# Feed-forward rows normed and turned block by block beside the output products

## The chip, the cores and the metric

The kernel runs on the 8 cores of one Trainium2 chip. Each core works alone on its share (no core talks to another): half of the 128-row blocks of one prompt stream, and four of the 32 running streams. The metric is the time of the slowest core in microseconds (us). The engines are named as in the profile: PE is the matrix engine, PEld its weight loads, ACT the scalar engine, DVE the vector engine, POOL GpSimd; SP only issues DMAs. Each engine runs its own instructions in the order in which they are written, and waits on semaphores.

## The reference, cut to what matters

```python
h   = rmsnorm(x, g_mix)                 # 1024 columns
z   = h @ w_in                          # q, k, v of two kinds of heads, gates; 8 heads each
o_a = DiffAttn(...)                     # chunk-causal, two softmax maps per head, lam
o_r = Retention(...)                    # per-frame causal, decaying state
mix = sigmoid(gate_a) * o_a + sigmoid(gate_r) * o_r
x   = x + mix @ w_o                                             # output products
h   = rmsnorm(x, g_ffn)                                         # feed-forward rows
x   = x + (silu(h @ w_ff_gate) * (h @ w_ff_up)) @ w_ff_down     # D_FF = 2816
x   = x + sigmoid(rmsnorm(x, g_ple) @ w_ple_gate) * (p @ w_ple)
```

`lam` comes from `lam_q` and `lam_k`, and four norms have gains; these small inputs are the "constants" of the change.

## The kernel before

**Tiling.** A core owns 17 blocks of 128 rows (`NOWN`): 16 of the prompt and one of samples. For keys and the state it also reads the 16 blocks of its neighbour ("other" blocks). The 8 heads times 17 blocks give 136 steps (`NSTEP`). Everything up to the output products is laid out in 143 slots (`NSLOT`), software-pipelined: in slot n every engine does its part of step n, of step n - 1 and so on. PE's part of a slot is a list of products (`projections(n)`), between which it puts attention scores (L573), weighted sums (L625) and small turns. In the first 16 slots the rows of x come in: SP loads them into a ring of three (`xt`, L1617), ACT squares them (L811), POOL takes the root (L1453, L1455), DVE norms them (L999), PE turns them (L425) and ACT or DVE copies them out.

**Output products.** From slot 137 on `WO_AT` says which blocks p of the merged rows are multiplied by `w_o` in which slot: blocks 0 to 6 in slot 137, 7 to 12 in slot 138, then one each in slots 139 to 142. A block is 16 products (`output_rows(p)`, L495), two halves of 8 into PSUM banks 4 and 5; DVE adds each half to x (L1272, `x1`). Slots 137 and 138 also hold the last 31 units of attention.

**Merged rows.** After the last slot comes a stage of its own for all 17 blocks: ACT squares x1[p] (`row_squares`, L947), POOL adds eps and takes the root (`root_rows`, L1481 and L1483), DVE writes the normed rows to `hbc` (`rows`, L1284), PE turns them with 8 transposes (`turn_rows`, L714) and ACT copies them to `h2T` (`rows_back`, L955). `h2T` is what the gate and up products read (`gate_up`, L730). Nothing of `gate_up` begins before these 17 blocks are turned, since PE's order has it so:

```python
        for p in range(NOWN):
            turn_rows(0, p)
        k = 0
        for g in range(len(FGROUPS)):
            for a, f in enumerate(FGROUPS[g]):
                gate_up(f)
```

**Feed-forward and tail.** 22 column groups of `gate_up` (ACT Silu L978, DVE product L1294), down products (L745, added by DVE at L1304), then the rows once more with `g_ple` and the last products (L774).

**Start.** SP issues x blocks 0 to 2 of its list, nine small constants (L1677, one semaphore `c2_in` for all nine), two tables of angles (L1622), x block 3 and on. Three engines wait for `c2_in` before slot 0: DVE between its rows 1 and 2, ACT (through DVE's `lam_done`, L898) before it squares row 2, and POOL before it writes the column of ones beside the values (L1509, `init_pool`), for which PE waits before its first product.

## Time and profile before

| | |
|---|---|
| median of 3 runs (lowest, highest) | 2144.97 us (2143.74, 2267.25) |
| profiled execution | 2146.95 us |
| its span, slowest core (core 2) | 2145.2 us |
| spans of the eight cores | 2134.3 to 2145.2 us |
| PE busy, share of the span | 1988.6 us, 93% |
| DVE, ACT, POOL busy | 59%, 54%, 43% |

The span runs from the first to the last instruction of a core; the execution's own time is 1.75 us longer than the slowest core's span. The stage times below are all of core 2, in us from its span's start.

### The profile page before, as it was taken

Reading aid. Unit: us, or ns where it says so; the run is one execution under the profiler, and the core shown is the slowest. Engines: PE = TensorE matmul, PEld = TensorE weight load, DVE = VectorE, ACT = ScalarE, POOL = GpSimd, SP = SyncE. Lnnn points to the kernel's source line nnn. Section 1 sums busy time; section 2 is a strip of 40 time slices with the busy share of each in tenths; the row PEclk is TensorE's granted clock in tenths of the full one; section 3 lists DMA queues with packets and bytes.
Section 4 is the critical chain, followed back from the end, with each engine's and each line's share of the span. In section 5 each row is a group of like instructions: output and inputs, shape, how many; then the busy total and the mean of one; then the engine's idle time right before and its main releaser. Section 6 shows DMA issues by size and latency. Waiting matters only on the chain.

```text
span 2145.2 us, 57050 instructions; the slowest of 8 cores (2134.3 to 2145.2 us)
## 1 busy us (share of the span) xinstructions
PE 1988.6 (93%) x16484; PEld 1253.9 (58%) x16768; DVE 1257.7 (59%) x3514; ACT 1151.9 (54%) x2435; POOL 914.0 (43%) x1561
## 2 busy tenths in 40 slices
PE   2778999999999999999999999999699999999987
PEld 1455667766766766766776776765344444444443
DVE  2676667667657667657658658654425244254465
ACT  2567766766776776776776785762610101101233
POOL 3765566566557557557557547530400000000010
PEclk9999999999999999999999999999699999999999
DMA  8964365255344445436427326440261321221012
GB/s 189 204 155 132 72 111 117 60 103 112 82 96 107 86 82 121 94 64 137 89 52 146 79 60 144 118 146 2 50 110 20 53 37 30 35 35 20 11 75 83
DMA packets 127949, 188.62 MB, mean 88 GB/s; under 512 B 13088, under 2 KB 84000, under 8 KB 127136
## 3 DMA queue, kind: packets, MB, share of 16 engines
q0 software_dynamic: 35872, 73.54, 22.6%
q1 hardware_dynamic: 91776, 111.43, 17.6%
q8 instruction: 145, 2.38, 0.5%
q14 instruction: 156, 1.28, 0.2%
HBM read 226.21 MB, written 32.24 MB: 120 GB/s over the span
## 4 chain that ended last, share of the span: by engine, by line
PE 81%; issue 5%; DVE 5%; ACT 4%; DMA 3%; POOL 1%; SPq 1%; DVEq 0%; ACTq 0%; POOLq 0%
PE psum L730 15%; PE psum L625 12%; PE psum L573 11%; PE psum L473 9%; PE psum L464 9%; PE psum L455 8%; PE psum L745 6%; PE psum L495 2%; DMA xt<-x_oth 1%; DMA xt<-x_own 1%; DVE x L1304 1%; PE psum L774 1%; DVE tz L1329 1%; ACT tz L991 1%; ACT PT L892 1%
## 5 line engine op out<-in xcount | busy, mean ns | idle before, releaser
L892 ACT ACTIVATE PT<-psum 128x512 bf16<-128x512 f32 x1152 | 685.0, 602 | 380.9 <-PE psum L573 267.0
L625 PE MATMUL psum<-Vx,PT 128*128 128x129 bf16 x4352 | 419.6, 220 | 32.0 <-ACT PT L892 14.8
L625 PEld LDWEIGHTS psum<-Vx,PT 128*128 128x128 bf16 x4352 | 324.8, 98 | 172.9 <-issue 36.6
L573 PE MATMUL psum<-QTz,KT 128*128 128x256 bf16 x2176 | 415.0, 272 | 6.0 <-ACT PT L892 2.5
L464 PE MATMUL psum<-W,hTo 128*128 128x512 bf16 x960 | 312.0, 384 | 27.8 <-POOL Vx L1509 23.0
L730 PE MATMUL psum<-h2T,Wgu 128*128 128x512 bf16 (+1 forms) x1728 | 325.7, 347 | 3.5 <-issue 1.6
L473 PE MATMUL psum<-W,hTo 128*128 128x512 bf16 x1000 | 309.7, 381 | 2.5
L455 PE MATMUL psum<-W,hTt 128*128 128x448 bf16 x1024 | 294.5, 352 | 0.0
L978 ACT ACTIVATE sg<-psum 128x512 bf16<-128x512 f32 (+1 forms) x110 | 58.6, 533 | 404.6 <-PE psum L730 402.8
L730 PEld LDWEIGHTS psum<-h2T,Wgu 128*128 128x128 bf16 x1760 | 158.6, 98 | 171.6 <-issue 5.1
L573 PEld LDWEIGHTS psum<-QTz,KT 128*128 128x128 bf16 x2176 | 186.3, 97 | 108.0 <-issue 22.4
L1476 POOL TENSOR_TENSOR rsz<-ssz,nhalf 128x6 f32<-128x6 f32 (+1 forms) x136 | 179.1, 1317 | 149.9 <-DVE ssz L1119 149.4
L1294 DVE TENSOR_TENSOR act<-psum,sg 128x512 bf16<-128x512 f32 (+1 forms) x110 | 67.3, 612 | 260.6 <-PE psum L730 253.5
L1573 POOL DMA_DIRECT2D Wgu<-w_gu x19 | 13.4, 705 | 357.6 <-PE psum L730 343.3
L1132 DVE TENSOR_TENSOR r<-zc,cs 128x192 f32<-128x192 f32 (+1 forms) x272 | 93.3, 383 | 117.0 <-ACT zc L848 116.4
L1304 DVE TENSOR_TENSOR x<-psum,x 128x512 f32<-128x512 f32 x204 | 137.7, 690 | 26.7 <-DVE x L1304 16.8
L1467 POOL TENSOR_TENSOR rsu<-ssu,nhalf 128x2 f32<-128x2 f32 x136 | 98.5, 726 | 106.1 <-DVE ssu L1075 105.6
L745 PE MATMUL psum<-Wd,act 128*128 128x512 bf16 x631 | 139.3, 379 | 0.8
L464 PEld LDWEIGHTS psum<-W,hTo 128*128 128x128 bf16 x1088 | 102.1, 98 | 56.6 <-issue 28.4
L473 PEld LDWEIGHTS psum<-W,hTo 128*128 128x128 bf16 x1088 | 100.2, 98 | 38.3 <-issue 3.0
L1422 POOL TENSOR_TENSOR Usq<-U 128x258 f32<-128x258 f32 x128 | 88.0, 688 | 74.6 <-DVE U L1025 70.1
L1142 DVE TENSOR_TENSOR nb<-zc,rsz 128x384 bf16<-128x384 f32 (+1 forms) x136 | 100.5, 739 | 15.8 <-POOL rsz L1476 12.5
(184 smaller groups left out, 3322.0 us busy)
## 6 DMA issues: line engine op xcount, KB each, us to landing
hTt<-hT_scr SPq DMA_DIRECT2D x112, 256.0 KB, 4.6
cs<-c_cs SPq DMA_DIRECT2D x136, 144.0 KB, 4.4
W<-w_in POOLq DMA_DIRECT2D x32, 512.0 KB, 16.2
KcT<-ckT POOLq DMA_DIRECT2D x32, 512.0 KB, 8.3
Vc<-cv POOLq DMA_DIRECT2D x32, 512.0 KB, 11.7
Wgu<-w_gu POOLq DMA_DIRECT2D x22, 512.0 KB, 6.5
xt<-x_own SPq DMA_DIRECT2D x17, 512.0 KB, 6.9
v_own<-zc SPq DMA_DIRECT2D x136, 64.0 KB, 1.8
```

Of the source, the lines that this page charges most:

```text
L455: ins = pe.matmul(pz[:, 0:448], lhsT=hTt[st.t % 4][:, kt, :], rhs=W[st.h % 2][:, kt, CK:CK + 448], start=(kt == 0), stop=(kt == 7))
L464: ins = pe.matmul(pz, lhsT=hTo[:, st.own, kt, :], rhs=W[st.h % 2][:, kt, 0:512], start=(kt == 0), stop=(kt == 7))
L473: ins = pe.matmul(pz, lhsT=hTo[:, pv.own, kt, :], rhs=W[pv.h % 2][:, kt, 512:1024], start=(kt == 0), stop=(kt == 7))
L573: ins = pe.matmul(ps[:, c * 256:(c + 1) * 256], lhsT=KT[:, place, c, :], rhs=QTz[st.n % 2][:, :, :].rearrange("p m q -> p (m q)"), start=T ...
L625: ins = pe.matmul(po[:, m * 129:(m + 1) * 129], lhsT=p_[:, c * 256 + m * 128:c * 256 + (m + 1) * 128], rhs=V[:, place, c, 0:129], start=(u ...
L730: ins = pe.matmul(bank(2 * half + tile % 2, 0, cw), lhsT=Wgu[f % 3][:, half, kt, :], rhs=h2T[:, kt, c0:c0 + cw], start=(kt == 0), stop=(kt ...
L745: ins = pe.matmul(bank(4 + 2 * (k % 2) + n2), lhsT=act_t[g % 2][:, a, p * 128:(p + 1) * 128], rhs=Wd[g % 2][:, a, n2 * 512:(n2 + 1) * 512] ...
L892: ins = act.activation(out=p_[:, :], in_=ps, func=AF.Exp, scale=0.125)
L1142: dve.tensor_tensor(out=bass.AP(nb[k], 128 * first, [[384, 128], [128, num], [64, 2], [1, 64]]), in0=bass.AP(zc[n % 3], 192 * first, [[704 ...
L1304: dve.tensor_tensor(out=x1[p][:, c], in0=bank(b + n2), in1=x1[p][:, c], op=ALU.add).then_inc(down_done.h, down_done.tick(g, p, n2))
L1467: pool.tensor_tensor(out=rsu[k][:, :], in0=ssu[k][:, :], in1=nhalf[:, 0:2], op=ALU.pow).then_inc(rsu_done.h, rsu_done.tick(m))
L1476: pool.tensor_tensor(out=rsz[:, 2 * first:6], in0=ssz[:, 2 * first:6], in1=nhalf[:, 2 * first:6], op=ALU.pow).then_inc(rsz_done.h, rsz_don ...
```

## The change

Three things are rewritten; no arithmetic changes.

1. **Rows beside the output products.** In the slots of `WO_AT`, after the additions of block p, each engine also does part of the row work of an earlier block: ACT squares block p and copies back block p - 3; POOL takes the root of p; DVE norms p - 1; PE turns p - 3 after the 16 products of p. What is left after the slots: PE turns block 14, and blocks 15 and 16 between the first tiles of `gate_up(0)`.
2. **Room for it.** `h2T` is now `mixT` itself (a turned block overwrites merged columns already multiplied, for which `mixT` is written in the order of `CORDER`); buffers of the feed-forward move; the turned rows go to PSUM bank 2 for blocks 0 to 10, bank 7 for 11 to 13, then 6 and 7 in turn (`turn_bank`). With one bank, the turn of p waits for the copy of p - 1. The gain row `gvc` is loaded in slot 134.
3. **Constants a slot later.** SP issues the angles and x block 3 ahead of the nine constants. DVE's constant work, ACT's exponential for lam and POOL's column of ones move behind slot 0, and PE waits for the ones only at its first weighted sum.

```diff
+CPOS = {lb: p for p, lb in enumerate(CORDER)}
-    h2T = at(126976, "h2T", [128, 8, TOK], BF16)
+    h2T = mixT
+    def turn_bank(which, p):
+        if which:
+            return 6
+        return 2 if p <= 10 else (7 if p <= 13 else 6 + p % 2)
@@ tensor_program, projections(n)
             for p in WO_AT.get(n, ()):
                 for _ in output_rows(p):
                     yield 216
+                if p >= 3:
+                    turn_rows(0, p - 3)
+        def turn_rows(which, p):
+            for v in hbc_done.due("pe", which, p): pe.wait_ge(hbc_done.h, v)
+            b = turn_bank(which, p)
+            if p >= 1:
+                for v in h_copied.due("pe", which, p - 1): pe.wait_ge(h_copied.h, v)
...
@@ weighted(gu)
+                for v in init_pool.due("pe", 0): pe.wait_ge(init_pool.h, v)
@@ ahead of slot 0
-        for v in init_pool.due("pe", 0): pe.wait_ge(init_pool.h, v)
@@ gate_up(f)
                 if f == 0:
-                    for v in h_copied.due("pe", 0, min(16, 4 * k + 3)): pe.wait_ge(h_copied.h, v)
+                    if 1 <= k <= 2:
+                        turn_rows(0, 14 + k)
...
+                    for v in h_copied.due("pe", 0, min(16, 4 * k + 3)): pe.wait_ge(h_copied.h, v)
-        for p in range(NOWN):
-            turn_rows(0, p)
+        turn_rows(0, 14)
@@ scalar_program
-        for v in lam_done.due("act", 1): act.wait_ge(lam_done.h, v)
-        act.activation(out=lex[:, :], in_=lred[:, :], func=AF.Exp).then_inc(lex_done.h, lex_done.tick(0))
+            for k, p in enumerate(WO_AT.get(n, ())):
+                todo.append((min(1.0, (k + 1) / len(WO_AT[n]) + 1.0 / U), "merged %d" % p))
+            todo = deque(sorted(todo, key=lambda part: part[0]))
+                    elif what.startswith("merged"):
+                        p = int(what[7:])
+                        row_squares(0, p)
+                        if p >= 3:
+                            rows_back(0, p - 3)
+            if n == 0:
+                for v in lam_done.due("act", 1): act.wait_ge(lam_done.h, v)
+                act.activation(out=lex[:, :], in_=lred[:, :], func=AF.Exp).then_inc(lex_done.h, lex_done.tick(0))
+                for v in c2_in.due("act", 0): act.wait_ge(c2_in.h, v)
+        rows_back(0, 14)
-        for p in range(NOWN):
-            row_squares(0, p)
-            if p >= 2:
-                rows_back(0, p - 2)
-        rows_back(0, 15)
-        rows_back(0, 16)
+                if tile < 2:
+                    rows_back(0, 15 + tile)
@@ vector_program
                     dve.tensor_tensor(out=x1[p][:, c], in0=bank(4 + n2), in1=x1[p][:, c], op=ALU.add).then_inc(x1_done.h, x1_done.tick(p, n2))
+                if p >= 1:
+                    rows(0, p - 1)
+            if n == 0:
+                constants()
-        for p in range(NOWN):
-            rows(0, p)
+        rows(0, 16)
@@ pool_program
-        for v in c2_in.due("pool", 0): pool.wait_ge(c2_in.h, v)
-        pool.tensor_copy(out=V[:, :, :, 128:129], in_=one[:, :].rearrange("p (a b c) -> p a b c", a=20, b=2)).then_inc(init_pool.h, init_pool.tick(0))
+            if n == 0:
+                for v in c2_in.due("pool", 0): pool.wait_ge(c2_in.h, v)
+                pool.tensor_copy(out=V[:, :, :, 128:129], in_=one[:, :].rearrange("p (a b c) -> p a b c", a=20, b=2)).then_inc(init_pool.h, init_pool.tick(0))
+            for p in WO_AT.get(n, ()):
+                root_rows(0, p)
-        for p in range(NOWN):
-            root_rows(0, p)
@@ sync_program
+        for n in range(2):
+            load_angles(n)
+        load_x(3)
         consts = [(eu[:, :], c_eu), (dec[:, :], c_dec), (stream[:, :], c_stream), (gqk[:, :], g_qk), (one[:, :], c_one),
-        for n in range(2):
-            load_angles(n)
-        load_x(3)
+            if n == NSTEP - 2:
+                for v in rs_out.due("sp", NH - 1): sp.wait_ge(rs_out.h, v)
+                for v in pv_sum.due("sp", STREAM_TASK[(7, 3)].last): sp.wait_ge(pv_sum.h, v)
+                sp.dma_start(out=gvc[:, :], in_=bc_rows(g_ffn.tensor, 0, D)).then_inc(gvc_in.h, gvc_in.tick16(0))
-        sp.dma_start(out=gvc[:, :], in_=bc_rows(g_ffn.tensor, 0, D)).then_inc(gvc_in.h, gvc_in.tick16(0))
```

What this makes of the instructions' order, at three places. First PE in slot 137, around the end of output block 3 (the `Wo` rows are output products, `QTz,KT` scores, `Vx,PT` weighted sums); before:

```order
L573 MATMUL psum<-QTz_96,KT 128x256 x2
L495 MATMUL psum<-Wo,mixT 128x512 x7
L625 MATMUL psum<-Vx,PT_90 128x129 x4
L495 MATMUL psum<-Wo,mixT 128x512
L573 MATMUL psum<-QTz_96,KT 128x256 x2
```

and with the change:

```order
L596 MATMUL psum<-QTz_96,KT 128x256 x2
L518 MATMUL psum<-Wo,mixT 128x512 x5
L501 MATMUL psum<-ident,hbc_199 128x128 x8
L518 MATMUL psum<-Wo,mixT 128x512 x2
L649 MATMUL psum<-Vx,PT_90 128x129 x4
L518 MATMUL psum<-Wo,mixT 128x512
L596 MATMUL psum<-QTz_96,KT 128x256 x2
```

The 8 transposes of row block 0 now stand between the last product of output block 3 and the first of block 4; 13 blocks are turned so. Beside it on ACT, in the same slot, the exponentials (`PT`) stood alone before; now the squares and the copy (whose target is `mixT`) stand between them:

```order
L904 ACTIVATE PT_91<-psum 128x512
L914 ACTIVATE junkc_194,msC<-x_3_167 128x1024
L922 ACTIVATE mixT<-psum 128x8x128
L904 ACTIVATE PT_92<-psum 128x512
L904 ACTIVATE PT_89<-psum 128x512
L914 ACTIVATE junkc_194,msC<-x_4_168 128x1024
L922 ACTIVATE mixT<-psum 128x8x128
```

Every exponential behind such a pair waits for it. Second, PE at the end of the output products and the start of `gate_up(0)` (`Wgu`); before:

```order
L495 MATMUL psum<-Wo,mixT 128x512 x28
L714 MATMUL psum<-ident,hbc_192 128x128 x8
L714 MATMUL psum<-ident,hbc_193 128x128 x8
L714 MATMUL psum<-ident,hbc_192 128x128 x8
L714 MATMUL psum<-ident,hbc_193 128x128 x8
```

(13 more such rows follow, then the 80 products of `gate_up(0)`) and with the change:

```order
L501 MATMUL psum<-ident,hbc_199 128x128 x8
L518 MATMUL psum<-Wo,mixT 128x512 x16
L501 MATMUL psum<-ident,hbc_200 128x128 x8
L501 MATMUL psum<-ident,hbc_199 128x128 x8
L743 MATMUL psum<-mixT,Wgu_181 128x512 x16
L501 MATMUL psum<-ident,hbc_200 128x128 x8
L743 MATMUL psum<-mixT,Wgu_181 128x512 x16
L501 MATMUL psum<-ident,hbc_199 128x128 x8
L743 MATMUL psum<-mixT,Wgu_181 128x512 x32
```

Only blocks 13 and 14 are turned back to back now, right behind output block 16. Third, SP at the start (`xt` are blocks of x, `cs` the angles); before:

```order
L1617 DMA xt_61<-x_own 128x1024
L1677 DMA eu<-c_eu 128x16
L1677 DMA dec<-c_dec 128x16
L1677 DMA stream<-c_stream 128x8
L1677 DMA gqk<-g_qk 128x2
L1677 DMA one<-c_one 128x40
L1677 DMA gk<-g_k 128x128
L1677 DMA gsub<-g_sub 128x128
L1677 DMA lqk<-lam_q 128x128
L1677 DMA lqk<-lam_k 128x128
L1622 DMA cs_86<-c_cs 128x288
L1622 DMA cs_87<-c_cs 128x288
```

and with the change (the nine constants follow the last of these rows, then x blocks 4 and 5):

```order
L1646 DMA xt_61<-x_own 128x1024
L1651 DMA cs_86<-c_cs 128x288
L1651 DMA cs_87<-c_cs 128x288
L1646 DMA xt_59<-x_oth 128x1024
L1709 DMA eu<-c_eu 128x16
```

x block 3 has moved ahead of all nine constants; it still waits until DVE has normed row 0.

## Rows read from the trace of the kernel before

**Rows 1.** The page: granted clock and DMA share in 40 slices.

```profile
PEclk9999999999999999999999999999699999999999
DMA  8964365255344445436427326440261321221012
```

**Rows 2.** PE in order of time (start, length): last output products, turned rows, gate-up.

```profile
1503.50 6.21 PE L495 MATMUL psum<-Wo,mixT 128*128 128x512 bf16 x28
1512.24 0.80 PE L714 MATMUL psum<-ident,hbc 128*128 128x128 bf16 x8 [2.54 <-DVE hbc L1284]
...
1547.50 12.87 PE L730 MATMUL psum<-h2T,Wgu 128*128 128x512 bf16 x52 [0.22 <-issue]
```

**Rows 3.** Busy time by stretches (PE, PEld, DVE, ACT, POOL, clock, DMA).

```profile
1547.40:1551.00 3.60, 3.50 (x11) 1.37 (x11) 0.00 (x0) 1.48 (x2) 0.00 (x0) 0.63 0.97 211
1509.70:1547.50 37.80, 17.01 (x137) 13.18 (x138) 22.43 (x18) 31.81 (x49) 21.93 (x33) 0.54 0.17 26
1430.00:1509.70 79.70, 74.80 (x481) 41.20 (x490) 33.77 (x78) 20.28 (x35) 8.10 (x16) 1.00 0.26 77
```

**Rows 4.** A turned block and what follows it, early in the span, PE.

```profile
57.55 0.61 PE L425 MATMUL psum<-ident,hb 128*128 128x128 bf16 x8
57.99 0.35 PE L455 MATMUL psum<-W,hTt 128*128 128x448 bf16 x1
```

**Rows 5.** The row work of one block on ACT, DVE and POOL.

```profile
1508.74 0.23 POOL L1481 TENSOR_SCALAR msC<-msC 128x1 f32<-128x1 f32 x1 [2.53 <-ACT junkc L947]
1519.96 1.05 ACT L947 ACTIVATE junkc<-x 128x1024 bf16<-128x1024 f32 x1
1520.91 0.19 ACT L947 ACTIVATION_READ_ACCUMULATOR junkc<-x 128x1 f32 x1
1521.22 1.02 ACT L955 ACTIVATE h2T<-psum 128x1024 bf16<-128x1024 bf16 x1
1520.75 1.28 DVE L1284 SCALAR_TENSOR_TENSOR hbc<-x,rsC,gvc 128x1024 bf16<-128x1024 f32 x1 [0.90 <-POOL rsC L1483]
1521.26 0.86 POOL L1481 TENSOR_SCALAR msC<-msC 128x1 f32<-128x1 f32 x1 [0.61 <-ACT junkc L947]
1522.27 0.56 POOL L1483 TENSOR_TENSOR rsC<-msC,nhalfC 128x1 f32<-128x1 f32 x1
```

**Rows 6.** Slot borders in the output stage and its end: PE, DVE, ACT.

```profile
1464.87 0.60 ACT L892 ACTIVATE PT<-psum 128x512 bf16<-128x512 f32 x1 [1.69 <-PE psum L575]
1466.40 0.35 DVE L1025 SCALAR_TENSOR_TENSOR U<-psum,r2l,U 128x128 f32<-128x128 f32 x1
1467.01 0.39 PE L625 MATMUL psum<-Vx,PT 128*128 128x129 bf16 x4 [1.10 <-DVE U L1025]
1475.48 0.60 ACT L892 ACTIVATE PT<-psum 128x512 bf16<-128x512 f32 x1 [0.92 <-PE psum L573]
1498.96 1.02 PE L495 MATMUL psum<-Wo,mixT 128*128 128x512 bf16 x4 [0.89 <-DVE x L1272]
1509.81 0.69 DVE L1272 TENSOR_TENSOR x<-psum,x 128x512 f32<-128x512 f32 x1 [0.96 <-PE psum L495]
```

**Rows 7.** The start: PE, DVE, POOL, SP's queue and ACT.

```profile
28.54 0.29 DVE L1212 TENSOR_TENSOR lqk<-lqk 128x128 f32<-128x128 f32 x1 [11.83 <-DMA lqk<-lam_k]
35.55 1.06 ACT L811 ACTIVATE junkx<-xt 128x1024 bf16<-128x1024 f32 x1 [0.64 <-DMA xt<-x_own]
36.79 3.15 PE L464 MATMUL psum<-W,hTo 128*128 128x512 bf16 x7 [23.00 <-POOL Vx L1509]
40.89 1.02 ACT L821 ACTIVATE hTt<-psum 128x1024 bf16<-128x1024 bf16 x1 [4.19 <-PE psum L425]
42.33 7.09 DMA xt<-x_own
52.30 1.01 PE L425 MATMUL psum<-ident,hb 128*128 128x128 bf16 x8 [6.17 <-ACT hTt L821]
```

**Rows 8.** DMA share in 2 us slices from 0 to 80 us.

```profile
DMA  0778999999999998448889999970653799999999
```

More of the change, by code:

```diff
@@ L479, in projections @@
                     yield 216
+                if p >= 3:
[5 more added lines that the diff above has]
+                for v in h_copied.due("pe", which, p - 1): pe.wait_ge(h_copied.h, v)
+            if which == 0 and p == 0:
+                for v in u_done.due("pe", max(t.step.n for t in TASKS if t.stream is None and OBANK[t.index] == 2)): pe.wait_ge(u_done.h, v)
+            if which == 0 and p == 11:
+                for v in st_done.due("pe", NSTEP): pe.wait_ge(st_done.h, v)
+            if which == 0 and p == 14:
+                for v in t_copied.due("pe", NSTEP + 3): pe.wait_ge(t_copied.h, v)
+            for kt in range(8):
+                ins = pe.transpose(out=bank(b).bitcast(BF16)[:, kt * 128:(kt + 1) * 128], in_=hbc[p % 2][:, kt * 128:(kt + 1) * 128], identity=ident[:, :])
+            ins.then_inc(h_turned.h, h_turned.tick(which, p))
         def output_rows(p):
@@ L494, in output_rows @@
                 for hh in range(8):
[L495 removed]
+                    ins = pe.matmul(bank(4 + n2), lhsT=mixT[:, hh, p * 128:(p + 1) * 128], rhs=Wo[:, hh, n2 * 512:(n2 + 1) * 512], start=(hh == 0), stop=(hh == 7))
                     if hh == 7:
@@ L702, in tensor_program @@
                     weighted(waiting.popleft()[0])
-        def turn_rows(which, p):
-            for v in hbc_done.due("pe", which, p): pe.wait_ge(hbc_done.h, v)
-            b = 6 + p % 2 if which == 0 else 6
-            if which == 0:
-                if p >= 2:
-                    for v in h_copied.due("pe", 0, p - 2): pe.wait_ge(h_copied.h, v)
-            elif p >= 1:
-                for v in h_copied.due("pe", 1, p - 1): pe.wait_ge(h_copied.h, v)
-            for kt in range(8):
-                ins = pe.transpose(out=bank(b).bitcast(BF16)[:, kt * 128:(kt + 1) * 128], in_=hbc[p % 2][:, kt * 128:(kt + 1) * 128], identity=ident[:, :])
-            ins.then_inc(h_turned.h, h_turned.tick(which, p))
         def gate_up(f):
@@ L893, in exponentials, with row_squares, rows_back @@
             ins.then_inc(pt_done.h, pt_done.tick(gu))
+        def row_squares(which, p):
+            for v in (x1_done.due("act", p, 1) if which == 0 else down_done.due("act", len(FGROUPS) - 1, p, 1)): act.wait_ge((down_done if which else x1_done).h, v)
+            c = which * NOWN + p
+            if c == 0:
+                for v in pv_sum.due("act", STREAM_TASK[(7, 3)].last): act.wait_ge(pv_sum.h, v)
+            if c:
+                for v in msC_done.due("act", c - 1): act.wait_ge(msC_done.h, v)
+            act.activation(out=junkc[which][:, :], in_=x1[p][:, :], func=AF.Square, scale=1.0 / 32, accum_out=msC[:, c:c + 1]).then_inc(msC_done.h, msC_done.tick(c))
+        def rows_back(which, p):
+            for v in h_turned.due("act", which, p): act.wait_ge(h_turned.h, v)
+            b = turn_bank(which, p)
+            if which and p >= 3:
+                for v in z_sum.due("act", p - 3): act.wait_ge(z_sum.h, v)
+            dst = h2T[:, :, p * 128:(p + 1) * 128] if which == 0 else h3T[p % 3][:, :, :]
+            act.activation(out=dst, in_=bank(b).bitcast(BF16).rearrange("p (k t) -> p k t", k=8), func=AF.Copy).then_inc(h_copied.h, h_copied.tick(which, p))
         x_squares(0)
         x_squares(1)
-        for v in lam_done.due("act", 1): act.wait_ge(lam_done.h, v)
-        act.activation(out=lex[:, :], in_=lred[:, :], func=AF.Exp).then_inc(lex_done.h, lex_done.tick(0))
         x_squares(2)
@@ L1272, in vector_program @@
                     dve.tensor_tensor(out=x1[p][:, c], in0=bank(4 + n2), in1=x1[p][:, c], op=ALU.add).then_inc(x1_done.h, x1_done.tick(p, n2))
-        def rows(which, p):
-            c = which * NOWN + p
-            if p == 0:
-                for v in gvc_in.due("dve", which): dve.wait_ge(gvc_in.h, v)
-            if p >= 2:
-                for v in h_turned.due("dve", which, p - 2): dve.wait_ge(h_turned.h, v)
-            elif which:
-                for v in h_turned.due("dve", 0, NOWN - 1): dve.wait_ge(h_turned.h, v)
-            for v in rsC_done.due("dve", c): dve.wait_ge(rsC_done.h, v)
-            dve.scalar_tensor_tensor(out=hbc[p % 2][:, :], in0=x1[p][:, :], scalar=rsC[:, c:c + 1], in1=gvc[:, :], op0=ALU.mult, op1=ALU.mult).then_inc(hbc_done.h, hbc_done.tick(which, p))
+                if p >= 1:
+                    rows(0, p - 1)
+            if n == 0:
+                constants()
         def gated(f):
```

83 lines of the change are left out of this document (40 added, 43 removed).

## The prediction

> **What bounds the kernel now.** First the page in slices [rows 1]: the granted clock of PE stands at 9 everywhere but in one slice of 40, where it is 6. PE is the engine that the end waits for (93% busy), so what counts is where PE stands still. I looked for that in two places, the slice with the low clock and the start.
>
> The low slice is the stage of merged rows. In order of time [rows 2], PE's last output product ends at 1503.50 + 6.21 = 1509.7 us, and the first gate-up product starts at 1547.50. The 37.8 us between hold only 17 x 8 transposes, each 8 waiting for DVE or ACT. Grouped [rows 3], the stretch has ACT busy for 31.81 of 37.80 us and a clock of 0.54, near the lower of the two levels (1.2 of 2.4 GHz). ACT sets the pace: square and readout 1.05 + 0.19, copy 1.02 [rows 5], in turn for 17 blocks. The low clock outlives the stage: over the first 3.6 us of gate-up it is 0.63 [rows 3].
>
> The start is a wait of 23.00 us, until 36.79, put down to POOL's column of ones [rows 7]. Behind it stand the constants: DVE waits until 28.54 for the last one.
>
> **The change part by part.** The sum is made against the profiled execution, 2146.95 us (span 2145.2 and 1.75 around it), and lowered at the end by the 2.0 us by which the median, 2144.97, lies under it.
>
> *The stage goes:* -37.8 us.
>
> *The clock at gate-up's start:* PE comes from dense products, not from waiting. 3.6 us at 0.63 are worth 2.3 us at the full clock: -1.3 us.
>
> *The 17 turns stay PE's work.* At the full clock a block costs 57.99 - 57.55 = 0.44 us [rows 4]: 17 x 0.44 = +7.5 us. Thirteen lie in the output stage, two behind it, two between gate-up's tiles.
>
> *ACT in the output stage* gets 1.24 + 1.02 us a block. One exponential takes 0.60, and ACT idles 0.92 us and more between two [rows 6]; over the 79.7 us it is busy for 20.3 [rows 3]. Some 15 blocks add 34 us, so it ends near 70% busy. DVE gets 1.28 us a block, 16 x 1.28 = 20 on 34 us of 80. Both fit on average, and the three blocks between product and turn cover the chain of one block: add 0.69, square 1.24, root 0.86 + 0.56, norm 1.28 [rows 5], about 5 us, against two blocks of over 4 us each. In the middle of a slot I cost this at nothing. If the cover fails, the second rival holds.
>
> *At slot borders there is no cover.* At 1467.01 PE waits 1.10 us for DVE, which comes from the last addition of the slot and then empties the attention sums (U, 1466.40) [rows 6]. One `hbc` of 1.28 now stands between these two, and ACT puts a square and a copy, 2.26 us, ahead of the exponential for which the same weighted sum waits (1464.87). Both are done about 1.3 us later than before. At the next border (1498.96, 0.89 us for the addition) it is the same 1.28. The turn ahead of each border fills 0.44 of it, but I take 2.2 us for the two and the single-block slots behind them: +2.2. The bounds: 0, if DVE and ACT are ahead; 8, if each of the six borders from slot 137 on costs one `hbc` in full.
>
> *The border is also where POOL and DVE meet.* POOL's addition on one column took 0.23 us while DVE was idle and 0.86 with an `hbc` running [rows 5]. The Trainium skill has a rule for it (SBUF — State Buffer, section "SBUF: two separate sides"): VectorE and GpSimd share a pair of ports as an exclusive lock, and a VectorE instruction with two SBUF inputs holds off a GpSimd one that reads SBUF until its end. The trace agrees, 0.86 against 0.23. By that rule each POOL root of the attention tail that meets an `hbc` gains up to 1.28 us; with one at each of two borders the sum would be 2.6 us higher, near 2116.
>
> *The end of the output products.* ACT squares block 16 before it copies back block 13, and with one bank PE may not turn block 14 before that copy. The last half's addition starts about 0.1 after the last product's end and takes 0.69 [rows 6], then 1.24, 1.02 and hand-offs of some 0.3: 3.4 us. Turn 13 fills 0.44, so PE stands for 2.9 us: +2.9. Bounds 0 and 5 (the chain with one more norm). Turns 15 and 16 find their rows ready, since a tile of gate-up covers them (16 products, 3.5 us).
>
> *The gain row* is loaded by SP behind slot 134's loads and waits for things long done: nothing. The table for Silu is loaded under gate-up's first tiles as before: nothing.
>
> *The start.* The wait of 23.00 us does not fall out whole. PE's first 8 products come earlier, but what follows needs the next turned block of x, and ACT copies that only after it has squared x block 4 (35.55, a wait for the DMA) [rows 7]. That block's transfer still has all constants ahead of it in SP's queue, and the 16 DMA engines are at 9 tenths from 8 to 30 us [rows 8]. So the copy that started at 40.89 can start at 35.55 + 1.24 = 36.8: 4.1 us earlier. Then x block 6, whose load (42.33, 7.09 us) held up ACT and through it PE for 6.17 us at 52.30 [rows 7], can be issued earlier, since DVE norms block 3 without waiting for PE: another 1 to 2 us. The constants, issued up to 9 us later, must land by about 40 us, when DVE comes to them; the queue had spent about 14 us on them. I take -5.0 for the start and let it reach the end, because the slots of head 0 go from transfer to transfer and shift as a whole. The bounds: 0, if the DMA engines set the pace all along, and 10, twice the estimate, if earlier loads also fill the idle slices between 54 and 62 us.
>
> **Sum:** -37.8 - 1.3 + 7.5 + 2.2 + 2.9 - 5.0 = -31.5; 2146.95 - 31.5 = 2115.5 for such an execution, **2113.5 us** for the median.
>
> **The rivals.**
>
> *The start gives nothing.* For it: the DMA share is 9 tenths wherever x comes in, and no byte is saved. Against it: the idle slices at 32 to 36 and 54 to 62 us [rows 8], which earlier issues can fill. It gives 2113.5 + 5.0 = 2118.5. The Trainium skill (DMA: Bandwidth & Descriptors, section "Measured (HBM→SBUF, 128 partitions, SWDGE, issued from GpSimd)") says that transfers under 64 KB are dominated by their descriptors; by it the constants cost their queue time wherever they stand, and this rival is what would follow.
>
> *The row work convoys with the products, slower than before.* ACT's copy of block p - 3 waits for PE's turn; PE's next weighted sum waits for the exponential behind that copy; PE's turn waits for DVE's `hbc`, which waits for ACT's square. If the lag of three blocks does not decouple these, each of the 14 blocks 3 to 16 adds ACT's 2.26 and DVE's 1.28, 3.5 us: 49.6 in place of the 5.1 of borders and end, which gives 2113.5 + 44.5 = 2158. It beats the removed stage from (37.8 + 1.3 + 5.0 - 7.5) / 14 = 2.6 us a block on. Against it: ACT's idle time between exponentials and the 5 us chain against 8 us of cover.
>
> *The start gives all of its wait.* If x blocks 4 to 6 land early too, the gain goes towards 15 or more: 2103.5 or below. For it: with large rows ahead of the constants, x block 3 comes sooner. Against it: block 4 does not.
>
> *The change does not do what it says:* each engine's order shows that it does; what could fail is that waits restore the old order, which is the convoy.
>
> **How the numbers follow.** Forecast 66% (2107 to 2117), start gives nothing 20% (to 2122 with its borders), start gives all or nearly 8%, convoy in part or whole 4%, something unseen in the moved buffers 2%. The bounds of the terms give -37.8 - 1.3 + 7.5 + 0 + 0 - 10 = -41.6 and -39.1 + 7.5 + 8 + 5 + 0 = -18.6, which is 2103.4 and 2126.4: the range is 2103 to 2127. A change of 2%, 43 us, is about what a measurement of this kernel can tell from none. Faster than that (below 2102) takes the full start and no waits: 0.05. Slower by that takes more than the priced convoy: 0.02. Within: 0.93.
>
> **What the profile after would show.** No slice with a low clock near slice 28, and gate-up's first products at the full clock. From the last output product to the first gate-up one about 3.8 us in place of 37.8, with PE waiting for ACT's copy in it. The output stage longer by 13 x 0.44 + 2.2, 8 us. First products of head 0 near 20 us, but the second turned block's copy near 37. PE waits of over 1 us inside slots 137 or 138 would make it wrong, and so would a wait for constants behind slot 0 that ends after 42 us.

## The result and the profile after

The changed kernel takes 2123.72 us (median of 4 executions, 2117.28 to 2246.66) against 2145.88 of the kernel before: a ratio of 0.989, 95% interval 0.9852 to 0.9928, 23.6 us less. One of the four was disturbed and is left out of the ratio; the other three have a mean of 2121.6. The profiled execution took 2120.52, with a span of 2118.9 on core 6.

The page's slices first, which answer to [rows 1]: slice 28 is at 9 now, and two slices at the very start are lower. They are hardly a new loss. The records of the clock begin only after the first products (at 24.9 us here, at 41.4 in the kernel before), and time without a record counts as full in this row. On core 2 the first seven products took 3.15 us in both kernels, 0.45 each, where 16 of the same size took 3.62 later on, 0.23 each.

```profile
PEclk7899999999999999999999999999999999999999
DMA  9964254244345426316326425523270311211011
```

The stretches of [rows 3], core 6: the output stage, the gap behind it, gate-up's first 3.6 us (columns as there).

```profile
1430.40:1518.20 87.80, 80.86 (x586) 47.07 (x598) 51.59 (x93) 45.91 (x75) 19.12 (x45) 1.00 0.19 62
1518.20:1522.00 3.80, 1.07 (x17) 0.86 (x16) 1.88 (x2) 2.06 (x3) 0.84 (x3) 1.00 0.00 0
1522.00:1525.60 3.60, 3.58 (x22) 1.80 (x22) 1.28 (x1) 2.83 (x3) 1.34 (x2) 1.00 0.34 40
```

37.80 us at a clock of 0.54 have become 3.80 at 1.00, and on this core gate-up starts at the full clock instead of 0.63. The output stage took up the row work: DVE went from 33.77 to 51.59 us busy, 17.8 more where 20 had been put in, and ACT from 20.28 to 45.91, 25.6 more where the prediction had put in 34 (13 copies and 14 more squares, not 15 pairs).

PE around the end of that stage on core 6, in order of time, answers to [rows 2]; below it ACT.

```profile
1514.60 3.62 PE L518 MATMUL psum<-Wo,mixT 128*128 128x512 bf16 x16
1518.05 0.61 PE L501 MATMUL psum<-ident,hbc 128*128 128x128 bf16 x8
1521.36 0.61 PE L501 MATMUL psum<-ident,hbc 128*128 128x128 bf16 x8 [2.70 <-ACT mixT L922]
1522.02 3.40 PE L743 MATMUL psum<-mixT,Wgu 128*128 128x512 bf16 x15
...
1519.16 1.06 ACT L914 ACTIVATE junkc<-x 128x1024 bf16<-128x1024 f32 x1 [1.84 <-DVE x L1306]
1520.12 0.19 ACT L914 ACTIVATION_READ_ACCUMULATOR junkc<-x 128x1 f32 x1
1520.21 1.00 ACT L922 ACTIVATE mixT<-psum 128x1024 bf16<-128x1024 bf16 x1
```

Turn 13 fills 0.44 us; turn 14 waits 2.70 for a copy that stands behind the square of block 16 on ACT. (The turned rows now go into `mixT`, so the copy carries that name.)

The borders of [rows 6], core 6: DVE and ACT ahead of PE's wait at the first one, then PE's five waits in the rest of the stage.

```profile
1466.65 1.28 DVE L1250 SCALAR_TENSOR_TENSOR hbc<-x,rsC,gvc 128x1024 bf16<-128x1024 f32 x1
1469.14 0.35 DVE L1043 SCALAR_TENSOR_TENSOR U<-psum,r2l,U 128x128 f32<-128x128 f32 x1
...
1467.93 1.00 ACT L922 ACTIVATE mixT<-psum 128x1024 bf16<-128x1024 bf16 x1
1468.84 0.59 ACT L904 ACTIVATE PT<-psum 128x512 bf16<-128x512 f32 x1
...
1469.78 0.39 PE L649 MATMUL psum<-Vx,PT 128*128 128x129 bf16 x4 [1.89 <-DVE U L1043]
1474.38 0.38 PE L518 MATMUL psum<-Wo,mixT 128*128 128x512 bf16 x1 [0.55 <-DVE x L1306]
1484.20 0.39 PE L649 MATMUL psum<-Vx,PT 128*128 128x129 bf16 x4 [0.51 <-ACT PT L904]
1500.32 0.39 PE L649 MATMUL psum<-Vx,PT 128*128 128x129 bf16 x4 [0.51 <-ACT PT L904]
1506.58 1.02 PE L518 MATMUL psum<-Wo,mixT 128*128 128x512 bf16 x4 [1.20 <-DVE x L1306]
```

Waits that were 1.10 and 0.89 are 1.89 and 1.20; two of 0.51 for an exponential are new, and no wait of PE in the stage passes 2 us.

The start, on core 2 as in [rows 7]: PE's waits, then ACT's square of x block 4 and the copy behind it, then SP's issue of the last constant and of block 4.

```profile
20.81 3.15 PE L470 MATMUL psum<-W,hTo 128*128 128x512 bf16 x7 [8.05 <-DMA W<-w_in]
37.47 1.01 PE L431 MATMUL psum<-ident,hb 128*128 128x128 bf16 x8 [12.38 <-ACT hTt L833]
...
35.27 1.06 ACT L823 ACTIVATE junkx<-xt 128x1024 bf16<-128x1024 f32 x1 [14.57 <-DMA xt<-x_own]
36.32 1.00 ACT L833 ACTIVATE hTt<-psum 128x1024 bf16<-128x1024 bf16 x1
...
16.93 0.91 SPq L1709 DMA_DIRECT2D lqk<-lam_k  x1
17.93 0.67 SPq L1646 DMA_DIRECT2D xt<-x_own  x1
```

The first products come 16 us earlier than the 36.79 of before, and then PE waits 12.38 us for block 4, whose square starts at 35.27, against 35.55 before. Of the 23.00 us of waiting, 20.4 are still there, under two other names. And core 2 is the best of the eight. Over all of them SP issued block 4 at 18.3 us (mean) instead of 15.8, its square started at 39.1 (35.3 to 44.1) instead of 35.4 (32.8 to 38.4), and the copy behind it at 40.1 (36.3 to 45.2) instead of 40.7 (37.8 to 43.7).

Where the difference lies, from the records of all eight cores (mean, and range in brackets). "Oth" is the first product with turned block 1, which is of the other rows; "output products start" and the times left of it are us from the span's start, the rest are lengths; the last column ends with PE's last product:

| | first product | first oth | first scores | output products start | output stage | gap | gate-up to end |
|---|---|---|---|---|---|---|---|
| before | 36.7 | 42.4 | 74.4 (70.6-79.2) | 1426.9 (1420.2-1430.3) | 79.4 | 37.4 | 591.0 |
| changed | 22.1 | 42.1 | 73.5 (68.7-78.4) | 1424.1 (1417.6-1430.5) | 87.7 | 3.7 | 590.7 |

The three columns on the right repeat from core to core (the stage within 0.1 us, the last column within 2) and give 8.3 - 33.7 - 0.3 = -25.7 us. The start is lost in a scatter of 9 to 13 us between cores and needs runs of its own.

### The profile page after: what moved, and what is told of

Its sections match the earlier page's. It is cut to its first block, busy times and chain, and to the rows that moved or that the text cites. A ratio compares the mean times of both kernels' runs of the same rounds, so it can differ in the third digit from the quotient of the medians.

```text
span 2118.9 us, 57065 instructions; the slowest of 8 cores (2104.5 to 2118.9 us)
## 1 busy us (share of the span) xinstructions
PE 1982.2 (94%) x16482; PEld 1250.2 (59%) x16768; DVE 1255.7 (59%) x3514; ACT 1150.1 (54%) x2435; POOL 905.5 (43%) x1561
## 4 chain that ended last, share of the span: by engine, by line
PE 82%; DVE 5%; issue 5%; ACT 3%; DMA 3%; POOL 1%; DVEq 0%; ACTq 0%; another core or an unknown queue 0%; POOLq 0%; SPq 0%
PE psum L743 15%; PE psum L649 12%; PE psum L596 11%; PE psum L479 9%; PE psum L470 9%; PE psum L461 8%; PE psum L758 6%; PE psum L518 2%; DMA xt<-x_own 2%; DVE x L1331 1%; DMA W<-w_in 1%; PE psum L787 1%; ACT PT L904 1%; DVE tz L1355 1%; ACT tz L1009 1%
## 5 line engine op out<-in xcount | busy, mean ns | idle before, releaser
L743 PE MATMUL psum<-mixT,Wgu 128*128 128x512 bf16 (+1 forms) x1728 | 324.8, 346 | 3.3 <-issue 1.3
L743 PEld LDWEIGHTS psum<-mixT,Wgu 128*128 128x128 bf16 x1760 | 158.0, 98 | 170.0 <-issue 3.1
L1428 POOL TENSOR_TENSOR GG<-gret,grn 128x128 f32<-128x128 f32 x128 | 58.2, 455 | 118.1 <-DVE gret L1066 116.9
```

Source lines behind the costliest of these rows:

```text
L743: ins = pe.matmul(bank(2 * half + tile % 2, 0, cw), lhsT=Wgu[f % 3][:, half, kt, :], rhs=h2T[:, kt, c0:c0 + cw], start=(kt == 0), stop=(kt ...
```

## The experiments

All times are ratios to the kernel before, run on the same chip. The columns of the table above stand again behind the last of them.

**Which half pays.** The start and the row work, each alone. The first kernel puts the start of before back into the changed kernel (the constant work of DVE, ACT and POOL too, which is cut here), the second puts only the new start into the kernel before.

```
 (rows only: the changed kernel, with)
         turn_x(0)
+        for v in init_pool.due("pe", 0): pe.wait_ge(init_pool.h, v)
...
         load_x(2)
-        for n in range(2):
-            load_angles(n)
-        load_x(3)
         consts = [...]
...
+        for n in range(2):
+            load_angles(n)
+        load_x(3)
         load_x(4)
```

> The changed kernel with the start of the kernel before (constants loaded and awaited ahead of slot 0). In the changed kernel's trace x block 4 lands at 35.3 us on core 2 as before (35.4), though PE's first products come 14 to 16 us earlier. Theory A, the start gives the end next to nothing because the DMA engines are at 9 tenths until block 4 has landed: this kernel takes all of the gain, some 24 us under the kernel before, and is within 3 us of the changed one; output stage 87.7 us, 3.8 us from the last output product to gate-up. Rival B, the prediction's term: the start gives 5 us and the row work fell short by as much: then this kernel stands 5 us over the changed one, 18 to 19 us under the kernel before.

> The kernel before with only the start of the changed one. Theory A: 0 to 3 us under the kernel before, first products near 22 us, but the copy of the second turned block not before 36 us, since block 4 lands at 35 to 38 us. Rival B: 5 us under it. Rival C, the constants that are now awaited behind slot 0 hold someone up: over it.

Measured: rows only 0.9879 (0.9861 to 0.9898), 25.9 us less than before; start only 0.999 (0.9981 to 1.0), 2.1 us less, interval 0 to 4. The changed kernel, with both, is at 0.989. The row work takes all of the gain that can be measured (theory A); the 5 us of the prediction's term lie outside the interval of the start alone. How far the table's means can be trusted shows here too: the rows-only kernel has the start of before, and its output products start 3.1 us earlier (1423.8 against 1426.9). PE on core 2 with the start alone:

```profile
22.10 3.15 PE L464 MATMUL psum<-W,hTo 128*128 128x512 bf16 x7 [8.86 <-DMA W<-w_in]
37.23 1.01 PE L425 MATMUL psum<-ident,hb 128*128 128x128 bf16 x8 [10.71 <-ACT hTt L821]
```

**What holds the start: ScalarE's order or the loads.** In slot 0 ACT copies turned block 1 only after it has squared block 4. One kernel turns the two round, another issues the constants behind blocks 4 and 5.

```
 (copy first)
+            if n == 0:
+                x_place(1)
             if 2 * n + 4 < NX:
...
-                        x_place(2 * n + 1)
+                        if n:
+                            x_place(2 * n + 1)
 (constants last)
         load_x(3)
+        load_x(4)
+        load_x(5)
         consts = [...]
...
-        load_x(4)
-        load_x(5)
```

> The changed kernel, but ScalarE copies turned block 1 of x before it squares block 4, which it now waits for from 20.7 to 35.3 us. PE's first products with the turned other block should start near 26 us in place of 40, and the turn of block 2 with them. If the order on ScalarE is what holds the start back, the output products start 3 us or more earlier (mean of the cores). If the landings of x blocks 4 to 7 set the pace, PE only idles elsewhere: 0 to 2 us.

> The changed kernel with the nine loads of constants issued behind x blocks 4 and 5. They are some 1400 packets of at most 512 bytes. If the DMA engines' work ahead of block 4 sets its landing, block 4 lands 2 to 4 us earlier than 35.3 us and the copy of turned block 1 with it; the constants then land near 40 us, when VectorE comes to them, and the end moves by at most 2 us. If the wait is for the queue's order and not for work, block 4 lands 6 us or more earlier (the loads took 6 us to issue).

Measured: copy first 0.9886 (0.987 to 0.9901), constants last 0.9874 (0.986 to 0.9888); neither can be told from the changed kernel or from the rows alone. But the traces moved. With the copy first, the first oth product came at 34.8 us (mean) instead of 42.1, and waited 8.09 us for a piece of W on core 2; the first scores at 72.6 instead of 73.5. With the constants last, block 4's square started at 25.36 on core 2 instead of 35.27: 8.0 us after the block's issue at 17.35, not 17.3 after (mean of the cores 8.3, not 20.8). That is not the 2 to 4 us that I had expected of the DMA engines' work, but the figure of the queue's order. ACT's square and copy, SP's issue of the last constant, and DVE, on core 2:

```profile
25.36 1.06 ACT L823 ACTIVATE junkx<-xt 128x1024 bf16<-128x1024 f32 x1 [3.04 <-DMA xt<-x_own]
27.18 1.02 ACT L833 ACTIVATE hTt<-psum 128x1024 bf16<-128x1024 bf16 x1 [0.67 <-PE psum L431]
...
24.86 0.67 SPq L1711 DMA_DIRECT2D lqk<-lam_k  x1
...
46.26 0.29 DVE L1226 TENSOR_TENSOR lqk<-lqk 128x128 f32<-128x128 f32 x1 [14.91 <-DMA lqk<-lam_k]
```

The 10 us came back as a wait of 14.91 us for the constants: the last of them was used 21.4 us after its issue, and PE's wait of 12.38 came back as one of 11.35 behind it. Ahead of block 4 the constants make it late; behind it they are late themselves. So their place alone does not decide, and their cost is the next thing to take away.

**The constants' cost.** The nine loads are 9 x 128 rows of 8 to 512 bytes, some 300 KB. They were laid out as two tables of 128 rows, with the same values in the same place of the queue.

```
-        consts = [(eu[:, :], c_eu), (dec[:, :], c_dec), (stream[:, :], c_stream), ...]
+        consts = [(packB[:, :], c_pack[1]), (packA[:, :], c_pack[0, :, 0:296])]
```

> The changed kernel with its nine loads of constants (1152 packets of 8 to 512 bytes by their shapes) laid out as two loads of 128 rows (256 packets of 1.2 KB) in the same place of the queue, with the same bytes and the same waits. With the constants behind blocks 4 and 5 block 4 landed at 25.4 us instead of 35.3, and the constants then held VectorE until 43.3. If the many small packets are what costs, block 4 lands at 25 to 28 us here and no one waits for the constants behind it: the output products start 3 to 8 us earlier. If the start is bounded by the bytes or by GpSimd's work of the first slots, block 4 lands early and the end still moves by under 2 us.

Measured: 0.9854 (0.984 to 0.9869), 2115.66 us; first scores at 68.3, output products at 1420.8, against 73.5 and 1424.1. ACT on core 2, and the stretch from 20 to 28 us by the windows, first of the changed kernel and then of this one (the last two columns are DMA share and GB/s):

```profile
28.42 1.06 ACT L813 ACTIVATE junkx<-xt 128x1024 bf16<-128x1024 f32 x1 [6.53 <-DMA xt<-x_own]
29.47 1.00 ACT L823 ACTIVATE hTt<-psum 128x1024 bf16<-128x1024 bf16 x1
```

```profile
20.00:28.00 8.00, 4.29 (x16) 1.95 (x16) 1.28 (x1) 0.69 (x2) 1.89 (x4) 1.00 0.97 107
```

```profile
20.00:28.00 8.00, 4.42 (x16) 1.91 (x16) 0.65 (x1) 1.15 (x2) 1.89 (x4) 1.00 1.06 209
```

The engines are full in both, at 0.97 and 1.06, and move 107 GB/s in one and 209 in the other. A DMA share of 9 tenths, on which the prediction had rested its rival, was not a limit of bytes. Most of it was not the constants' either. By the DMA records of this stretch the time of the changed kernel, shared out over 16 engines, is 6.0 us for 709 packets of W (1 KB each, POOL's queue) and 1.7 for some 650 packets of constants, and no row of x moved. With two loads it is 4.2 us for 480 packets of W, 1.1 for the two tables and 3.1 for 226 rows of x of 4 KB. I read this so that the constants hold up SP's queue, packet by packet beside W, more than they take of the engines' time; no run tests that alone. What this run does not take apart: four of the nine loads read one row of 512 bytes 128 times, and the tables hold those rows written out, so fewer packets and another source came together. The first scores' 5.2 us reach the output products as 3.3, no more than the means scatter from run to run, and the ratios, 0.9854 against 0.9879 for the rows alone, point the same way with intervals that overlap a little: a gain of some 4 us is likely, not shown.

With the copy first on top of it:

> The constants in two loads, and ScalarE copies turned block 1 ahead of squaring block 4. With the constants' small packets gone, the copy is the next thing in ScalarE's order that a DMA holds up (6.5 us). If the order now decides: output products start 2 us or more earlier than with the packed constants alone (1420.8). If the landings of the later x blocks and GpSimd's chain of the first slots decide, as with the copy first alone: within 2 us.

Measured: 0.9858 (0.9839 to 0.9876); output products at 1417.8, 3.0 us earlier than with the packed constants by the traces, and nothing by the time. This stays open. The chain that ends last shows what comes next; with the packed constants, core 2:

```profile
16.41 11.82 DMA xt<-x_own
33.36 11.36 DMA xt<-x_oth
49.42 1.43 POOL rb L1376
52.98 1.34 POOL knf L1394
56.12 0.81 POOL W L1358
56.93 1.26 POOL W L1358 x2
63.94 1.04 POOL vrs L1461
```

From 48 to 65 us it runs over POOL: roots, keys, and the issue of the next head's loads.

**The wait at the end.** Turned block 14 goes to PSUM bank 6 and block 13 is in bank 7, yet the program lets turn 14 wait for the copy of block 13.

```
             if p >= 1:
-                for v in h_copied.due("pe", which, p - 1): ...
+                back = p - 2 if which == 0 and p == 14 else p - 1
+                for v in h_copied.due("pe", which, back): ...
```

> The changed kernel, but TensorE turns block 14 without waiting for the copy of block 13, whose bank is another. In the changed kernel that wait is 2.70 us, and 3.8 us lie between the last output product and gate-up. By the prediction's step (the end wait is ScalarE's square of block 16 and copy of block 13 ahead of turn 14) the gap falls to two turns, 0.9 to 1.1 us, and gate-up's start and the end come 2.7 us earlier. Rival: the copies of blocks 14 and 15 then come late and the wait moves behind gate-up's first tile: the gap falls and the stretch from gate-up to the end grows by 1 to 3 us.

Measured: 0.9859 (0.9843 to 0.9876); gap 0.8 us in place of 3.7, gate-up to the end 590.4. PE:

```profile
1514.01 3.62 PE L519 MATMUL psum<-Wo,mixT 128*128 128x512 bf16 x16
1517.46 1.06 PE L502 MATMUL psum<-ident,hbc 128*128 128x128 bf16 x16
1518.36 3.62 PE L744 MATMUL psum<-mixT,Wgu 128*128 128x512 bf16 x16
1521.81 0.61 PE L502 MATMUL psum<-ident,hbc 128*128 128x128 bf16 x8
```

The whole 2.9 us was this one wait, and nothing took its place: the first tile of gate-up covers ACT's copies.

The wait cost something more. In the eight kernels here that have it as the changed one does (that one itself, rows only, copy first, constants last, packed, packed with the copy first, norm late, border free), 33 of 64 cores show a granted clock of 0.53 to 0.75 over gate-up's first 3.6 us: two cores of the changed kernel (0.58 and 0.73) and six of the rows-only one. Before it fell, PE had gone from dense products over turn 13 into 2.7 us of waiting. With the wait gone all eight cores stand at 1.00, and so do the eight of the combined kernel below. Core 5 of the rows-only kernel took 5.30 us for the 16 products that take 3.62 above:

```profile
1516.98 0.61 PE L501 MATMUL psum<-ident,hbc 128*128 128x128 bf16 x8 [2.71 <-ACT mixT L922]
1517.42 5.30 PE L743 MATMUL psum<-mixT,Wgu 128*128 128x512 bf16 x16
```

**The borders.** The norm of the border's block was moved behind the next slot's sums; in a second kernel ACT's square and copy went behind the next slot's first exponential too.

```
             if n > NSTEP and TASKS_OF[n - 1]:
                 sums_out(TASKS_OF[n - 1][-1])
+            if n - 1 in (NSTEP + 1, NSTEP + 2):
+                rows(0, WO_AT[n - 1][-1] - 1)
...
-                if p >= 1:
+                if p >= 1 and not (n in (NSTEP + 1, NSTEP + 2) and p == WO_AT[n][-1]):
                     rows(0, p - 1)
 (second kernel, ScalarE; its old place is skipped likewise)
+            if n - 1 in (NSTEP + 1, NSTEP + 2):
+                todo.append((0.0, "merged %d" % WO_AT[n - 1][-1]))
```

> The changed kernel, but VectorE norms the last block of slots 138 and 137 (blocks 12 and 6, each queued before the border) behind the next slot's attention sums. The wait for the sums at the first border is 1.89 us in the changed kernel and 1.10 in the kernel before. If the norm alone makes it longer, it falls to 1.1 and the output stage from 87.7 to 86 us. If ScalarE's square and copy ahead of the exponential are late by the same time (the exponential of the changed kernel ends at 1469.4, 0.3 us before the product starts), the wait hardly moves: stage 87.4 or more.

> As e6, and ScalarE too squares and copies the border's block behind the next slot's first exponential. If norm and square share the border's wait, both borders fall to the waits of the kernel before (1.10 and 0.89 from 1.89 and 1.20) and the two waits of 0.51 us for an exponential may stay: output stage about 86.3 us, 1.4 less. If nothing of it comes from the row work, 87.7.

PE at the first border, core 2, first with the norm late, then with both late:

```profile
1466.09 0.39 PE L649 MATMUL psum<-Vx,PT 128*128 128x129 bf16 x4 [1.89 <-ACT PT L904]
```

```profile
1463.73 0.39 PE L649 MATMUL psum<-Vx,PT 128*128 128x129 bf16 x4 [0.65 <-DVE U L1046]
```

With the norm gone the wait is still 1.89 us, only its releaser is another; with both gone it is 0.65. Output stage 87.9 and 86.7. By the time of the whole the two cannot be told from the changed kernel (0.9871, 0.9856 to 0.9885, and 0.9874, 0.9857 to 0.989). In the changed kernel's rows above, DVE's sums end at 1469.49 and ACT's exponential at 1469.43. A wait whose two causes end that close has to be taken from both.

**The convoy.** Each block turned one block behind its products, and copied likewise (that edit is left out below); only block 16 is turned after the slots.

```
-                if p >= 3:
-                    turn_rows(0, p - 3)
+                if p >= 1:
+                    turn_rows(0, p - 1)
```

> The changed kernel with each block turned one block after its output products, not three, and copied back likewise. It measures the convoy, a rival of the prediction, which was priced at 3.5 us a block for 14 blocks (and at 2.6 us as the point from which the change loses). By that price the output stage grows from 87.7 to 130 us or more, and TensorE waits for VectorE's norm or ScalarE's copy at each block. If the engines' idle time covers the chain even at this lag, it grows by under 10 us. The lag of three blocks is then or is not what makes the change pay.

Measured: 1.0071 (1.0057 to 1.0086), 15 us slower than before; output stage 127.3 us (mean), gap 5.6. PE on core 2, two of the blocks:

```profile
1439.91 0.61 PE L501 MATMUL psum<-ident,hbc 128*128 128x128 bf16 x8 [2.14 <-DVE hbc L1246]
1447.11 0.61 PE L501 MATMUL psum<-ident,hbc 128*128 128x128 bf16 x8 [2.25 <-DVE hbc L1246]
```

PE waits for VectorE's norm at nearly every block. The stage is 39.6 us longer than in the changed kernel. Of these 29.8 are waits (36.0 in sum instead of 6.2) and 1.3 three more turns; most of the other 8.5 goes with the clock, whose mean over the stage is 0.92 to 0.95 here and 1.00 there: an estimate from these figures is 127.3 x 0.056 = 7 us. With 79.4 + 37.4 = 116.8 us before for the two stages and 127.3 + 5.6 = 132.9 here, the convoy loses; at a lag of three the same work sums to 91.4.

**All together.** Packed constants, the free turn and the free borders.

> The constants in two loads, turn 14 without its wait, and the borders' blocks normed and squared behind the border, all three on the changed kernel. If the three effects add: output products start as with the packed constants (1420.8 us, mean of the cores), output stage 86.7 us, gap to gate-up 0.8 us: 4 us under the kernel with the packed constants alone, 2111 to 2113 us, ratio 0.984 to 0.983. If the blocks that now come late hold up gate-up's first tiles: 2114 or more.

Measured: 2108.61 us, 0.9824 (0.981 to 0.9838), 37.8 us under the kernel before and faster than the changed one. It is also below the 2111 to 2113 that had been expected from adding the effects: output products and gate-up's start at the full clock gave 2 and 1 us more than was counted, by the traces; the first of these is within their scatter.

| mean of the cores | first oth | first scores | output products start | output stage | gap | gate-up to end |
|---|---|---|---|---|---|---|
| rows only | 41.9 | 74.0 | 1423.8 | 87.7 | 3.8 | 591.7 |
| start only | 40.2 | 71.6 | 1421.0 | 79.4 | 37.4 | 590.8 |
| copy first | 34.8 | 72.6 | 1423.2 | 87.7 | 3.8 | 591.7 |
| constants last | 33.4 | 72.5 | 1424.3 | 87.7 | 3.7 | 591.3 |
| packed | 36.9 | 68.3 | 1420.8 | 87.7 | 3.8 | 591.4 |
| packed, copy first | 35.7 | 67.6 | 1417.8 | 87.7 | 3.8 | 591.3 |
| turn 14 free | 41.8 | 73.2 | 1425.0 | 87.7 | 0.8 | 590.4 |
| norm late | 41.5 | 73.0 | 1423.5 | 87.9 | 3.7 | 591.2 |
| border free | 42.9 | 74.1 | 1427.2 | 86.7 | 3.8 | 591.3 |
| combined | 36.2 | 67.5 | 1418.9 | 86.7 | 0.8 | 590.4 |
| lag one | 41.5 | 72.9 | 1422.9 | 127.3 | 5.6 | 590.4 |

## Why the prediction was right, and where not

The direction, the range (2103 to 2127) and the mechanism of the row work held. The forecast of 2113.5 was 10 us under the measured 2123.72 (by the ratio, 31.5 us of gain forecast and 23.6 measured), and the step that failed is the start. Its 5 us are the part of the miss that the runs explain; the rest lies inside the interval of the changed kernel's ratio, 15 to 32 us of gain.

- *The stage goes, 37.8, and the end of the output products, 2.9 and a turn.* The profiled core of before lost 37.8 us and of after kept 3.80 us, the 3.8 that was forecast. The wait for block 13's copy was named rightly: taking it away took 2.9 us. Its reason was not the one bank of the prediction, as the two blocks lie in two banks: the program waited for a copy that it did not need.
- *The clock.* 1.00 over gate-up's first 3.6 us on six of eight cores. From gate-up's start to the end 591.0 became 590.7, though two turns (0.9) are now in it, so 1.2 of the 1.3 us are there in this execution. But the reason given, that PE comes from dense products and not from waiting, held only in part: it waits 2.7 us in between, and with six cores at the low clock the rows-only kernel has 591.7, which leaves 0.2. With the wait gone it is 590.4, which makes 1.5.
- *Turns and borders.* The stage grew by 8.3 us where 8 had been forecast: 13 turns 5.7, waits 2.2, and 0.4 that I can't place. The waits: 0.79 more at the first border (1.10 to 1.89), 0.31 at the second, and 1.02 in the middle of slots, where the prediction had costed the work at nothing. The last 0.12, on core 6, are at one addition. The size is right, its split is not: one exponential in each of the two slots came 0.5 us too late.
- *The port that POOL and DVE share.* The prediction had put up to 2.6 us on it, after the Trainium skill (SBUF — State Buffer, section "SBUF: two separate sides"). In the removed stage of before, where 14 of 15 root additions began while a norm ran, their mean was 0.756 us; in the output stage of the changed kernel it is 0.249 for 16, since none of them overlaps a norm. The prediction had read its short case wrongly: at 1508.74 DVE was not idle but at the end of an addition to x, which has one input in PSUM and one in SBUF. Another such addition covered the whole root addition at 1509.96, which took 0.23 all the same. POOL's work for the attention tail met no norm either: `rsu` took 0.699 against 0.695 of before, and no wait of PE there ends at POOL. The lock is there, as the first number shows, but nothing ran into it, and the sum without that term stands. Lines of before and after, POOL (mean ns after the comma):

```profile
L1481 POOL TENSOR_SCALAR msC<-msC 128x1 f32<-128x1 f32 x15 | 11.3, 756 | 10.9 <-ACT junkc L947 10.9
```

```profile
L1507 POOL TENSOR_SCALAR msC<-msC 128x1 f32<-128x1 f32 x16 | 4.0, 249 | 56.3 <-ACT junkc L914 56.3
L1493 POOL TENSOR_TENSOR rsu<-ssu,nhalf 128x2 f32<-128x2 f32 x4 | 2.8, 699 | 3.0 <-DVE ssu L1093 3.0
```

- *The start, -5.0: wrong, and by mechanism.* The sentence that failed first is "So the copy that started at 40.89 can start at 35.55 + 1.24 = 36.8: 4.1 us earlier", which takes block 4's landing as fixed. On core 2 it came true, at 36.32, but that was the luck of the core that was looked at. Over the eight the copy came 0.6 us earlier, since block 4 was issued 2.5 us later, with all nine constants still ahead of it, and its square started 3.7 us later. Block 6's square came earlier as forecast, at 46.9 instead of 49.0 (means). The next sentence failed as well, "and let it reach the end, because the slots of head 0 go from transfer to transfer": they do so only until 48 us, then over POOL, and even the 9 us of the constants-last kernel at the first oth product were 1.0 at the first scores. Six of the kernels here have the new start as it stands (changed, start only, turn 14 free, norm late, border free, lag one) and two the old one (before, rows only). On average the copy stands at 39.7 us against 40.4, the first scores at 73.0 against 74.2, the output products at 1424.0 against 1425.4: about 1 us. By the time alone the term is -2.1 (-4 to 0), and on top of the row work it is nothing that these runs can see (0.989 against 0.9879).
- *The rival that came in is "the start gives nothing"*, 2118.5, which had 20%. It drew on the Trainium skill (DMA: Bandwidth & Descriptors, section "Measured (HBM→SBUF, 128 partitions, SWDGE, issued from GpSimd)"): transfers under 64 KB are dominated by their descriptors. I had concluded that the constants cost their queue time wherever they stand; five of the nine are smaller than 64 KB, four are just that size. The trace agrees on the packets: in the stretch from 20 to 28 us those of 8 and of 32 bytes took 22 ns each, and rows of x of 4 KB 216 ns in the packed kernel. It agrees on the queue too: behind the constants 512 KB landed after 17.3 us on core 2, ahead of them after 8.0, and behind the packed ones after 12.0. The other ground of the rival, the full DMA share, was not what held the start. I had the rule beside the sum and gave it too little; its own consequence, that fewer descriptors shorten the start, was the thing to test.
- *The convoy* stayed a rival, and the run at a lag of one shows that it was a real one. In the prediction's terms, stage and gap without the 17 turns, it cost 132.9 - 79.4 - 7.5 = 46.0 us, 3.3 for each of 14 blocks, against 3.5 priced and 2.6 from which the change loses. The size is near; the parts were not priced so, as some 7 of the 46 go with the clock.

The row work alone explains the time by its parts: -25.7 by the traces of the changed kernel (-24.6 by that of the rows-only one, whose clock was low on six cores), -25.9 by the ratio of the rows-only kernel, -26.5 by the prediction's terms without the start. That the changed kernel's own median lies 2 us above the rows-only kernel's ratio is inside both intervals: two of its executions, 2120.52 and 2117.28, lie at the rows-only kernel's level, and the third took 2126.92 with a mean clock of 0.974 and 0.978 on two cores. Why it did is not settled.

## What to carry to other kernels

Take a serial stage apart by its chain, and place each link behind work that lasts longer than the chain: with a lag of three blocks the rows alone gave 25.9 us here, with a lag of one the kernel lost 15. When a wait is moved, ask which landing or engine is next, whether its own issue moves too, and follow it to the end of the phase on every core before booking the gain. Count a start's packets before its order: putting nine loads into two brought the first scores 5 us forward, rearranging them 1. And look at the clock behind a wait that seems small: with 2.7 us of it ahead, 16 products took 5.30 us on one core instead of 3.62.

## What the hardware showed that I had not expected

- The DMA engines were full for 8 us at 107 GB/s with the nine constants' loads in the queue and at 209 with two: the share of busy time says little about what is left to gain. 6.0 of the 7.75 us that were busy at 107 GB/s were W's packets of 1 KB.
- 512 KB issued at nearly the same time landed after 8.0, 12.0 or 17.3 us on core 2 (from issue to use, mean of the cores, 8.3, 11.1 and 20.8), by what stood ahead of them in the queue.
- PE's wait at a border kept its 1.89 us to the hundredth when one of its two causes was taken away.
- After dense products, one turn and a wait of 2.7 us the granted clock was low at gate-up's start on 33 of 64 cores, 0.53 to 0.75 over 3.6 us; without the wait on none of 16.
- A low clock followed the early products: 0.51 from 28 to 40 us on core 2 of the changed kernel, where PE was busy for 2.53 us of 12 after waiting 12.38 for the copy. The products ahead of that wait were no faster, 0.45 us each as in the kernel before, so the early start bought PE no lasting full clock.

```profile
28.00:40.00 12.00, 2.53 (x13) 1.57 (x14) 1.41 (x2) 2.87 (x4) 0.78 (x2) 0.51 1.07 247
```
